# Prompt attention: scores in pairs on the row halves, values turned round on the column halves

## The chip, the cores and the metric

The kernel runs on one NeuronCore of one Trainium2 chip. The metric is the device time of one execution in microseconds (us), lower is better. Durations of single instructions come from one profiled execution. In the profile, PE is TensorE's matmuls, PEld its weight loads, DVE is VectorE, ACT is ScalarE, POOL is GpSimd, and SP the engine that issues most of the transfers; a q behind a name (DVEq) is that engine's sequencer. L348 is line 348 of the kernel.

## The reference

One step of a hybrid decoder layer on a prompt of 1024 tokens and 8 sample tokens, all in float32: sliding-window attention and a Mamba-2 scan side by side, cross-attention into a memory, and a retrieval of experts. The change is in the prompt's sliding-window attention alone. It has 16 query heads in 4 groups, each group with one key head (KV = 4, GROUP = 4, head width 64). Queries go in blocks of 128; a block sees its own 128 keys and the 128 before.

```python
def sink_attention(q, k, v, bias, mask, sinks):
    s = jnp.einsum('...qkgd,...skd->...kgqs', q, k).astype(jnp.float32) * (ATT_HEAD_DIM ** -0.5) + bias
    s = jnp.where(mask, s, -jnp.inf)
    ...
    p = jax.nn.softmax(jnp.concatenate([s, sink], axis=-1), axis=-1)[..., :-1]
    return jnp.einsum('...kgqs,...skd->...qkgd', p.astype(v.dtype), v)
```

Ahead of it stand an RMSNorm and one projection that gives q, k and v; behind it an RMSNorm of the 1024 outputs of a token.

## The kernel before

The kernel is a row of stages, each with a program for every engine and a barrier of all engines at its end (`Stage.__exit__`, lines 126 and 128). The prompt attention, `attention_prompt`, is the first; the sample tokens' attention follows.

The stage goes through 8 tiles of 128 queries. One turn of every engine's loop works on tile t (the back: scores, softmax, values) and, between its parts, on tile t+1 (the front: projection of q, k and v) and on the rows of tile t+2 (the transposes of x). The order in each engine's program is written out by hand, and the engines wait for each other on semaphores; nothing is reordered by a planner. Turns 0, 6 and 7 are written out, 1 to 5 are a loop; turn 6 has no rows to turn and turn 7 has no front.

TensorE's order in a turn is `turn` (from line 383): half a projection (`project`, line 321: four blocks of 128 x 512, each of which shows as two passes in the profile), `scores(t, 0)`, half a projection, `scores(t, 1)`, half, `turn_p(0)`, `scores(2)`, half, `mix(0)`, `turn_p(1)`, `scores(3)`, half, `mix(1)`, `turn_p(2)`, half, `turn_q` (the queries of tile t+1), `mix(2)`, `turn_p(3)`, `turn_k`, `rows`, `mix(3)`.

- `scores(t, g)` (line 348) does the four heads of key head g: 128 queries against 256 keys, contraction over 64. The queries and keys of an even key head lie in partitions 0 to 63, those of an odd one in 64 to 127, so all four matmuls of a group use the same row half of the array.
- VectorE's `softmax_top(t, g)` (lines 616 to 626) adds the bias and finds the maxima; ScalarE's `exponentials` (line 483) makes the probabilities and their sums.
- `turn_p(t, g)` (line 363) transposes them on TensorE (8 transposes), ScalarE's `turned_p` (line 497) copies them out of PSUM.
- `mix(t, g)` (line 377) multiplies by the values: the stationary operand is a head's turned probabilities (128 x 128), the moving one 64 columns of values. Eight matmuls for a group.
- VectorE's `outputs(t, g)` (lines 634 to 639) divides by the sum and writes the rows of `o`; ScalarE squares `o` at the turn's end (line 515), POOL makes the reciprocal root of it (lines 537 to 543), and VectorE's `scaled(t)` (line 647) scales `o` in the next turn, after its second softmax; SP stores that and then loads the x of tile t+3 (`store`, `load`).

ScalarE's order is `exponentials(g)`, the copies of the projected queries (`queries`, line 460, for g < 2), `turned_p(g)`, and for g = 2 the copies of the turned queries (`turned_q`, line 472), after which `exponentials(3)` stands.

Each PSUM bank has a written order of uses (`Fills`): 3 and 4 the scores, 5 and 6 the turned probabilities, 7 the values. A use waits until the one before it in its bank has been read.

Of the kernel before, what the change touches and what calls it, by code (L numbers as in the profile page):

```python
# [137 lines left out]
def attention_prompt(nc, io, psum, shared, w_qkv, w_zx):  # L138
# [6 lines left out]
    ident, bias, sinks, gain = shared["ident"], shared["bias"], shared["sinks"], shared["gain_mix"]  # L145
    with Stage(nc) as stage:
# [23 lines left out]
        o = sb("att_o", [P, D])  # L170
        oms = sb("att_oms", [P, 1])
# [11 lines left out]
        back_fills = Fills(sem, "att_back", order)  # L183

# [24 lines left out]
        mixed = event("att_mixed", KV)  # L209
        o_ready = event("att_o_ready")  # L210
# [80 lines left out]
        def _(pe):  # L291
# [46 lines left out]
            def scores(t, g, first):  # L338
                if g == 0:
                    pe.wait_ge(qT_ready.sem, qT_ready.this(t))  # L340
                    pe.wait_ge(kT_ready.sem, kT_ready.this(t))
                lo, hi = (g % 2) * HD, (g % 2 + 1) * HD
# [8 lines left out]
                if g == KV - 1:  # L351
                    pe.drain()
                    pe.sem_inc(scored.sem, 1)

            def turn_p(t, g, first):

                pe.wait_ge(p_ready.sem, p_ready.this(t, g + 1))
                for h in range(2):
                    out, full = begin(f"t{g}{h}", t)
                    for r in (2 * h, 2 * h + 1):  # L360
                        for part in (1,) if first else (0, 1):
                            at = ((r % 2) * 2 + part) * P
                            ins = nc.tensor.transpose(out[:, at:at + P], logits[:, g % 2, r, part * P:(part + 1) * P], ident[:])
# [4 lines left out]
            def mix(t, g, first):  # L368

                if g == 0:  # L370
                    pe.wait_ge(v_ready.sem, v_ready.this(t))
                pe.wait_ge(pT_ready.sem, pT_ready.this(t, g + 1))
                out, full = begin(f"o{g}", t)
                parts = (1,) if first else (0, 1)
                for r in range(GROUP):
                    for part in parts:
                        ins = nc.tensor.matmul(out[:, r * HD:(r + 1) * HD], pT[:, g % 2, r, part, :], values[:, part, g * HD:(g + 1) * HD],
                                               start=(part == parts[0]), stop=(part == 1))
                ins.then_inc(full, 1)
                pe.drain()  # L380
                pe.sem_inc(mixed.sem, 1)

            def turn(t, u, v, first=False):
# [3 lines left out]
                scores(t, 0, first)  # L387
                if front:
                    project(0, 1, u)
# [28 lines left out]
            for e in (projected, p_turned, mixed, scored):  # L418
# [20 lines left out]
            turn(TILES - 1, None, None)  # L439

        @block.scalar
        def _(act):
# [34 lines left out]
            def exponentials(t, g, first):  # L477

                off = P if first else 0
                act.wait_ge(ntop_ready.sem, ntop_ready.this(t, g + 1))  # L480
                for r in range(GROUP):
                    h = g * GROUP + r
                    nc.scalar.activation(logits[:, g % 2, r, off:2 * P], logits[:, g % 2, r, off:2 * P], ACT.Exp,
# [3494 lines left out]
```

## Time and profile before

| what | value |
|---|---|
| three runs | 4142.16, 4152.98, 4158.61 us (median 4152.98) |
| profiled execution | span 4159.7 us; no other time of it is reported |
| TensorE matmul busy over the span | 3163.9 us (76%) |
| VectorE, ScalarE, POOL busy | 2464.7, 1303.7, 1315.4 us |
| mean granted TensorE clock over the span | 0.872 of 2.4 GHz |
| prompt attention | from the start to the barrier, which lets VectorE go on at 433.9 us |

Shares over the whole span say little here: the later stages have other limits (the chain that ended last is for 24% transfers of expert rows). The change is in the first tenth of the span, and the stretches of that tenth are what to read.

### The profile page before, as it was taken

The page shows a single profiled execution, that of the slowest core. Times are in us where ns is not written, and L with a number is a line of the kernel's source. Part 1 is how long each engine was busy: PE and PEld are TensorE (multiplying, and loading weights), DVE is VectorE, ACT ScalarE, POOL GpSimd, SP SyncE. Part 2 cuts the span into 40 slices and gives each one's busy share as a digit, 9 for nine tenths or more (in the row PEclk, how much of TensorE's full clock was granted, in tenths as well). Part 3 has the DMA queues.
Part 4 walks back from the last instruction along what each step waited for, and adds up shares of the span by engine and source line. Part 5 has one row for each costly group of instructions (what it writes and reads, how often), then busy time and mean ns, then how long its engine had stood idle before and what let it go on. Part 6 is the DMA issues. An engine that isn't in the chain of part 4 may idle for free.

```text
span 4159.7 us, 50954 instructions
## 1 busy us (share of the span) xinstructions
PE 3163.9 (76%) x16163; PEld 1505.8 (36%) x16163; DVE 2464.7 (59%) x5528; ACT 1303.7 (31%) x3922; POOL 1315.4 (32%) x1194
## 2 busy tenths in 40 slices
PE   8998688786877777688687768876698667566665
PEld 4556345434443333334254323422334321122211
DVE  2333456442556788655467884545777754558874
ACT  2333223200233433224244432333323322223331
POOL 0000033200233434234333443344333333434443
PEclk9998799788999989899898889997899878878877
DMA  6100100272999999999999999999999999999997
GB/s 215 41 30 16 61 16 20 77 315 102 386 393 417 416 396 399 371 419 419 413 419 410 407 398 419 414 420 413 403 380 406 386 419 419 413 417 416 418 390 302
DMA packets 250407, 1350.96 MB, mean 325 GB/s; under 512 B 30347, under 2 KB 57812, under 8 KB 116612
## 3 DMA queue, kind: packets, MB, share of 16 engines
q0 software_dynamic: 148608, 1082.20, 63.6%
q1 hardware_dynamic: 100836, 265.79, 17.1%
q8 instruction: 119, 1.95, 0.2%
q14 instruction: 124, 1.02, 0.1%
q10 hardware_dynamic: 720, 0.00, 0.0%
HBM read 1314.46 MB, written 35.60 MB: 325 GB/s over the span
## 4 chain that ended last, share of the span: by engine, by line
DMA 29%; PE 17%; DVE 17%; ACT 5%; issue 4%; DVEq 2%; ACTq 1%; POOL 0%; SPq 0%; POOLq 0%
DMA ex_ring<-in_expert_uv,ex_idx 24%; DVE ex_ring L3427 9%; PE psum L2717 8%; PE psum L2970 4%; ACT ex_diag L3129 2%; PE psum L2693 2%; PE psum L2989 2%; DMA pair_p<-scratch_mixed 1%; DMA ex_chunk<-in_read_wq 1%; DVEq L3430 1%; ACT ex_weight L3124 1%; ACT ex_dots L3120 1%; ACTq L3125 1%; DVE ex_top_at L3322 1%; DVE ex_match L3380 1%
## 5 line engine op out<-in xcount | busy, mean ns | idle before, releaser
L2717 PE MATMUL psum<-ex_ring,ex_diag 64*64 64x512 f32 x8192 | 1229.8, 725 | 716.1 <-ACT ex_diag L3129 703.4
L2634 POOL DMA_INDIRECT ex_ring<-in_expert_uv,ex_idx x1024 | 1161.7, 1134 | 1923.8 <-PE psum L2717 1693.5
L3427 DVE CUSTOM_DVE_ANT_0 ex_ring<-ex_ring,ex_x_rows 128x1024 f32<-128x1024 f32 x1024 | 1247.7, 1225 | 772.2 <-DMA ex_ring<-in_expert_uv,ex_idx 686.8
L2717 PEld LDWEIGHTS psum<-ex_ring,ex_diag 64*64 64x64 f32 x8192 | 300.8, 151 | 1393.5 <-ACT ex_diag L3129 952.4
L3120 ACT ACTIVATE ex_dots<-ex_dots 128x2 f32<-128x2 f32 x512 | 104.1, 203 | 1804.0 <-DVEq L3430 1803.1
L3129 ACT ACTIVATE ex_diag<-ex_unit,ex_weight 128x64 f32<-128x64 f32 x1024 | 300.5, 340 | 36.1 <-issue 1.0
L2693 PE MATMUL psum<-ex_xT,ex_chunk 128*128 128x256 f32 (+2 forms) x1280 | 279.0, 364 | 7.0 <-DMA ex_chunk<-in_route_wq 5.7
L2693 PEld LDWEIGHTS psum<-ex_xT,ex_chunk 128*128 128x128 f32 x1280 | 213.0, 201 | 174.0 <-issue 148.9
L3124 ACT ACTIVATE ex_weight<-ex_gates,ex_dots 128x1 f32<-128x1 f32 x1024 | 245.9, 287 | 36.5 <-issue 1.4
L2970 PE MATMUL psum<-ex_chunk,pair_turned_rows 128*128 128x512 f32 (+1 forms) x512 | 241.3, 609 | 0.2
L1145 PE MATMUL psum<-w_zx,ssd_hT 128*128 128x512 f32 (+1 forms) x480 | 185.3, 543 | 17.8 <-DMA ssd_hT<-scratch_hT 17.4
L321 PE MATMUL psum<-w_qkv,att_hT 128*128 128x512 f32 x384 | 186.7, 634 | 10.4 <-DMA w_qkv<-in_w_in 4.0
L2970 PEld LDWEIGHTS psum<-ex_chunk,pair_turned_rows 128*128 128x128 f32 (+1 forms) x512 | 85.6, 180 | 137.3 <-issue 132.4
L1145 PEld LDWEIGHTS psum<-w_zx,ssd_hT 128*128 128x128 f32 x480 | 86.3, 193 | 114.8 <-issue 96.5
L2989 PE MATMUL psum<-pair_turned_rows,ex_chunk 128*128 128x256 f32 (+1 forms) x512 | 110.4, 369 | 22.5 <-DMA ex_chunk<-in_read_wq 22.5
L3037 PE MATMUL psum<-ex_chunk,pair_turned_rows 128*128 128x512 f32 (+1 forms) x256 | 122.1, 611 | 1.4 <-DMA ex_chunk<-in_w_mo 1.4
L321 PEld LDWEIGHTS psum<-w_qkv,att_hT 128*128 128x128 f32 x384 | 73.4, 200 | 101.1 <-issue 94.0
L2989 PEld LDWEIGHTS psum<-pair_turned_rows,ex_chunk 128*128 128x128 f32 x512 | 89.5, 197 | 52.4 <-DMA ex_chunk<-in_read_wq 24.2
L616 DVE TENSOR_TENSOR att_turned<-psum,bias 128x512 f32<-128x512 f32 (+1 forms) x64 | 41.8, 658 | 99.6 <-PE psum L348 98.6
L3120 ACT ACT_TABLE_LOAD x78 | 100.1, 1283 | 2.0
L537 POOL TENSOR_TENSOR att_ms<-att_ms,att_part 128x1 f32<-128x1 f32 x8 | 1.5, 189 | 301.9 <-ACTq L447 301.9
L3427 DVE DVE_READ_ACCUMULATOR2_ANT ex_dots<- 128x1 f32 x1024 | 84.6, 83 | 0.0
(519 smaller groups left out, 3573.9 us busy)
## 6 DMA issues: line engine op xcount, KB each, us to landing
ex_chunk<-in_route_wq SPq DMA_DIRECT2D x80, 512.0 KB, 8.7
ex_chunk<-in_w_out SPq DMA_DIRECT2D x64, 512.0 KB, 8.0
ex_ring<-in_expert_uv,ex_idx POOLq DMA_INDIRECT x1024, 15.6
ex_chunk<-in_read_wq SPq DMA_DIRECT2D x32, 512.0 KB, 9.0
ex_chunk<-in_w_mo SPq DMA_DIRECT2D x32, 512.0 KB, 8.6
w_zx<-in_w_in SPq DMA_DIRECT2D x1, 10304.0 KB, 34.5
ex_chunk<-in_zx_blocks SPq DMA_DIRECT2D x20, 512.0 KB, 16.0
w_out<-in_w_out SPq DMA_DIRECT2D x2, 4096.0 KB
```

Source lines behind the costliest of these rows:

```text
L321: ins = nc.tensor.matmul(out[:], hT[:, b, :], w_qkv[:, b, c * BANK:(c + 1) * BANK], start=(b == 0), stop=(b == DB - 1))
L1145: ins = nc.tensor.matmul(out[:, 0:n], hT[:, b, :], w_zx[:, b, col:col + n], start=(b == 0), stop=(b == DB - 1))
L2634: nc.gpsimd.indirect_dma_start(out=ring[:, n % RING, :], out_offset=None, in_=io["expert_uv"], in_offset=bass.IndirectOffsetOnAxis(ap=idx[ ...
L2693: ins = nc.tensor.matmul(psum[6 + k % 2][:, 0:n], w[:, b, :], xT[:, b, 0:n], start=(b == 0), stop=(b == DB - 1))
L2717: ins = nc.tensor.matmul(psum[r][c * HP:(c + 1) * HP, :], diag[half, q % 3, s, :], ring[half, n % RING, D + c * BANK:D + (c + 1) * BANK], ...
L2970: ins = nc.tensor.matmul(psum[2 + 2 * a + c][0:n, :], mT[:, b, a * P:a * P + n], w[:, c * BANK:(c + 1) * BANK], start=(b == 0), stop=(b == ...
L2989: ins = nc.tensor.matmul(psum[2 + d % 4][:, 0:columns_of(g)], w[:, b, :], hT[:, b, 0:columns_of(g)], start=(b == 0), stop=(b == DB - 1), s ...
L3037: ins = nc.tensor.matmul(psum[2 + 2 * a + c][0:n, :], oT[:, b, a * P:a * P + n], w[:, c * BANK:(c + 1) * BANK], start=(b == 0), stop=(b == ...
L3120: nc.scalar.activation(dots[:, q % 8, :], dots[:, q % 8, :], ACT.Gelu)
L3124: nc.scalar.activation(weight[:, q % 2, s:s + 1], gates[:, g % 2, a, at:at + 1], ACT.Copy, scale=dots[:, q % 8, s:s + 1])
L3129: ins = nc.scalar.activation(diag[:, q % 3, s, :], unit[:], ACT.Copy, scale=weight[:, q % 2, s:s + 1])
L3427: nc.vector.tensor_tensor_reduce(ring[:, n % RING, 0:D], ring[:, n % RING, 0:D], x_rows[:, tile % 3, :], 1.0, 0.0, ALU.mult, ALU.add, dots ...
```

## The change

Heads are taken in four units instead of four key heads. Unit j belongs to the pair of key heads j // 2 and holds two query heads of each, so its four score matmuls lie half in partitions 0 to 63 and half in 64 to 127. `scores` waits for both banks first and issues the two sides in turn, one to bank 3 and one to bank 4.

`mix` turns its operands round: the stationary operand is 64 columns of values of one key head, the moving one the turned probabilities of two heads (256 columns). The result stands turned round, with head width along the partitions: one key head of the pair in partitions 0 to 63, the other in 64 to 127. Two units fill one bank (o0 or o1 in bank 7). ScalarE copies it to a new buffer oT (`take_oT`), TensorE transposes it back (`turn_back`, four transposes, to b0 or b1, also in bank 7), and VectorE's `outputs` then divides by the sums, eight heads at a time in two instructions. The sums and reciprocals become a part of their own, `totals`. The second half of a tile is turned back in the next turn, so the outputs' square, reciprocal root, scaling, store and the load behind it come later in it. oT lies in a buffer that a later stage uses for 8 partitions, which now takes all 128.

```diff
-        for g in range(KV):
-            order += [(f"s{g}0", 3), (f"s{g}1", 4)]
-        for g in range(KV):
-            order += [(f"t{g}0", 5), (f"t{g}1", 6), (f"o{g}", 7)]
+        for j in range(UNITS):
+            order += [(f"s{j}0", 3), (f"s{j}1", 4), (f"t{j}0", 5), (f"t{j}1", 6)]
+        for pair in range(2):
+            order += [(f"o{pair}", 7), (f"b{pair}", 7)]
...
-                for h in range(2):
-                    out, full = begin(f"s{g}{h}", t)
-                    for r in (2 * h, 2 * h + 1):
-                        at = (r % 2) * 2 * P
-                        ins = nc.tensor.matmul(out[:, at + off:at + 2 * P], qT[lo:hi, 4 * (g // 2) + r, :], kT[lo:hi, g // 2, off:2 * P],
-                                               start=True, stop=True)
-                    ins.then_inc(full, 1)
+                sides = [begin(f"s{j}{e}", t) for e in range(2)]
+                for i in range(2):
+                    for e, (out, full) in enumerate(sides):
+                        rows_of, at = slice(e * HD, (e + 1) * HD), i * 2 * P
+                        ins = nc.tensor.matmul(out[:, at + off:at + 2 * P], qT[rows_of, 4 * (j // 2) + 2 * (j % 2) + i, :],
+                                               kT[rows_of, j // 2, off:2 * P], start=True, stop=True)
+                        if i:
+                            ins.then_inc(full, 1)
...
-                for r in range(GROUP):
-                    for part in parts:
-                        ins = nc.tensor.matmul(out[:, r * HD:(r + 1) * HD], pT[:, g % 2, r, part, :], values[:, part, g * HD:(g + 1) * HD],
-                                               start=(part == parts[0]), stop=(part == 1))
-                ins.then_inc(full, 1)
+                for part in parts:
+                    for e in range(2):
+                        g = 2 * pair + e
+                        nc.tensor.matmul(out[e * HD:(e + 1) * HD, half * 2 * P:(half + 1) * 2 * P], values[:, part, g * HD:(g + 1) * HD],
+                                         pT[:, j % 2, 2 * e:2 * e + 2, part, :], start=(part == parts[0]), stop=(part == 1), skip_group_check=True)
                 pe.drain()
                 pe.sem_inc(mixed.sem, 1)
+                if half:
+                    pe.sem_inc(f.full[bank], 1)
+
+            def turn_back(t, pair):
+
+                pe.wait_ge(oT_ready.sem, oT_ready.this(t, pair + 1))
+                turned(f"b{pair}", t, [oT[:, r, :] for r in range(GROUP)])
+                pe.drain()
+                pe.sem_inc(o_turned.sem, 1)
...
                 scores(t, 0, first)
+                if not first:
+                    turn_back(t - 1, 1)
...
                     turn_q(u)
+                turn_back(t, 0)
                 mix(t, 2, first)
...
+            def take_oT(t, pair):
+
+                act.wait_ge(o_turned.sem, o_turned.this(t, pair) if pair else o_turned.last(t))
+                f, bank, src = fill(f"o{pair}")
+                act.wait_ge(f.full[bank], f.at(f"o{pair}", t))
+                nc.scalar.copy(oT, src[:].rearrange("p (r t) -> p r t", r=GROUP)).then_inc(f.free[bank], 1)
+                act.drain()
+                act.sem_inc(oT_ready.sem, 1)
...
+                for j in range(UNITS):
+                    exponentials(t, j, first)
+                    if j == 1 and not first:
+                        squares_out(t - 1)
+                    if front and j < 2:
+                        queries(j, u)
+                    turned_p(t, j, first)
+                    if j == 2:
+                        take_oT(t, 0)
+                    if front and j == 2:
+                        turned_q(u)
+                if v is not None:
+                    squares(v)
+                take_oT(t, 1)
...
+            def outputs(t, pair):
+
+                src, free = full(f"b{pair}", t)
+                for half in range(2):
+                    j = 2 * pair + half
+                    out = o[:, pair * BANK:(pair + 1) * BANK].rearrange("p (e r d) -> p r e d", e=2, r=GROUP)[:, 2 * half:2 * half + 2]
+                    ins = nc.vector.tensor_tensor(out, src[:].rearrange("p (r e d) -> p r e d", r=GROUP, e=2)[:, 2 * half:2 * half + 2],
+                                                  unit(rtotal, j).rearrange("p e i -> p i e")[:, :, :, None].broadcast_to([P, 2, 2, HD]), ALU.mult)
+                ins.then_inc(free, 1)
...
                 softmax_top(t, 0, first)
+                if not first:
+                    outputs(t - 1, 1)
                 softmax_top(t, 1, first)
+                totals(t, 0)
+                softmax_top(t, 2, first)
+                totals(t, 1)
                 if not first:
                     scaled(t - 1)
-                softmax_top(t, 2, first)
-                outputs(t, 0)
                 softmax_top(t, 3, first)
-                outputs(t, 1)
                 if front:
                     keys_values(u)
-                outputs(t, 2)
+                totals(t, 2)
+                outputs(t, 0)
                 if front:
                     next_keys(u)
                 if v is not None:
                     rows(v)
-                outputs(t, 3)
-                dve.drain()
-                dve.sem_inc(o_ready.sem, 1)
+                totals(t, 3)
```

## Rows read from the trace of the kernel before

**Rows 1.** Busy time by stretch: tiles 1 to 4, tile 4, tile 5, tile 7.

```profile
core 0: us, PE busy (x) PEld busy (x) DVE busy (x) ACT busy (x) POOL busy (x), PEclk, DMA share, GB/s
87.50:289.10 201.60, 184.75 (x776) 115.11 (x776) 76.68 (x177) 72.36 (x217) 7.83 (x24) 0.94 0.09 31
238.30:289.10 50.80, 46.63 (x194) 28.36 (x194) 19.11 (x44) 17.96 (x55) 1.96 (x6) 0.94 0.07 22
289.10:336.80 47.70, 43.66 (x194) 27.31 (x194) 19.16 (x44) 17.92 (x54) 1.96 (x6) 1.00 0.09 32
383.80:426.00 42.20, 36.62 (x128) 30.02 (x128) 16.36 (x40) 14.89 (x47) 0.98 (x3) 0.50 0.03 13
```

**Rows 2.** TensorE's timeline, tile 5: start, length, line, count, [idle before <-releaser].

```profile
289.16 3.69 PE L321 MATMUL psum<-w_qkv,att_hT 128*128 128x512 f32 x8 [0.72 <-issue]
292.79 1.99 PE L348 MATMUL psum<-att_kT,att_qT 64*128 64x256 f32 x8
...
310.53 1.90 PE L377 MATMUL psum<-att_values,att_turned 128*128 128x64 f32 x16
312.68 1.07 PE L363 MATMUL psum<-ident,att_turned 128*128 128x128 f32 x8 [0.26 <-issue]
313.99 1.99 PE L348 MATMUL psum<-att_kT,att_qT 64*128 64x256 f32 x8 [0.24 <-issue]
...
326.97 1.09 PE L301 MATMUL psum<-ident,att_q 128*128 128x128 f32 x8 [0.33 <-issue]
327.89 1.90 PE L377 MATMUL psum<-att_values,att_turned 128*128 128x64 f32 x16
331.17 1.09 PE L363 MATMUL psum<-ident,att_turned 128*128 128x128 f32 x8 [1.38 <-ACTq L487]
...
334.38 1.97 PE L377 MATMUL psum<-att_values,att_turned 128*128 128x64 f32 x16 [0.25 <-issue]
336.83 3.67 PE L321 MATMUL psum<-w_qkv,att_hT 128*128 128x512 f32 x8 [0.49 <-issue]
```

**Rows 3.** Tile 5 by form: count, busy us, mean ns, idle before.

```profile
L348 PE MATMUL psum<-att_kT,att_qT 64*128 64x256 f32 x32 | 8.0, 389 | 0.5 <-issue 0.5
```

**Rows 4.** ScalarE's timeline, tile 5.

```profile
310.73 0.84 ACT L460 ACTIVATE att_q<-psum,att_rstd 128x256 f32<-128x256 f32 x2 [2.82 <-PE psum L321]
...
327.65 1.08 ACT L472 ACTIVATE att_qT<-psum 128x512 f32<-128x512 f32 x2 [4.09 <-PE psum L301]
...
336.89 1.06 ACT L515 ACTIVATE att_junk<-att_o 128x1024 f32<-128x1024 f32 x1 [2.57 <-DVEq L669]
```

**Rows 5.** VectorE's timeline, end of tile 5.

```profile
326.67 0.75 DVE L585 TENSOR_SCALAR att_kv<-psum,att_rstd 128x512 f32<-128x512 f32 x1 [4.70 <-PE psum L321]
...
329.83 0.42 DVE L639 TENSOR_TENSOR att_o<-psum,att_rtotal 128x256 f32<-128x256 f32 x1 [1.85 <-PE psum L377]
...
333.73 1.52 DVE L576 TENSOR_TENSOR att_hT<-psum,gains 128x512 f32<-128x512 f32 x2 [0.32 <-PE psum L301]
```

**Rows 6.** VectorE's timeline, first work behind the stage's barrier.

```profile
433.91 0.27 DVE L881 MEMSET sat_q_heads<- 128x256 f32 x1 [4.91 <-PEq L128]
```

**Rows 7.** TensorE's timeline in two later stages: quarters, and four column strips.

```profile
3002.50 1.95 PE L2717 MATMUL psum<-ex_ring,ex_diag 64*64 64x512 f32 x16
...
465.38 0.63 PE L849 MATMUL psum<-sat_v_cache,sat_pT 128*16 128x256 f32 x8
```

**Rows 8.** TensorE's weight loads for the column strips.

```profile
465.38 0.13 PEld L849 LDWEIGHTS psum<-sat_v_cache,sat_pT 128*16 128x16 f32 x8 [0.33 <-issue]
```

**Rows 9.** TensorE's timeline, tile 0.

```profile
50.84 1.16 PE L348 MATMUL psum<-att_kT,att_qT 64*128 64x128 f32 x8
```

**Rows 10.** TensorE's timeline, tile 7.

```profile
412.17 1.94 PE L363 MATMUL psum<-ident,att_turned 128*128 128x128 f32 x8 [0.26 <-issue]
414.82 3.68 PE L377 MATMUL psum<-att_values,att_turned 128*128 128x64 f32 x16 [0.71 <-ACTq L499]
```

**Rows 11.** TensorE's timeline, end of tile 3 and start of tile 4.

```profile
233.92 3.65 PE L377 MATMUL psum<-att_values,att_turned 128*128 128x64 f32 x16 [0.25 <-issue]
238.28 6.69 PE L321 MATMUL psum<-w_qkv,att_hT 128*128 128x512 f32 x8 [0.72 <-issue]
```

More of the change, by code:

```diff
@@ L439, in _ @@
             turn(TILES - 1, None, None)
+            turn_back(TILES - 1, 1)
         @block.scalar
@@ L488, in exponentials, with turned_p @@
                 act.sem_inc(p_ready.sem, 1)
-            def turned_p(t, g, first):
-                act.wait_ge(mixed.sem, mixed.this(t, g - 1) if g >= 2 else mixed.last(t))
+            def turned_p(t, j, first):
+                act.wait_ge(mixed.sem, mixed.this(t, j - 1) if j >= 2 else mixed.last(t))
                 for h in range(2):
-                    f, bank, src = fill(f"t{g}{h}")
-                    act.wait_ge(f.full[bank], f.at(f"t{g}{h}", t))
+                    f, bank, src = fill(f"t{j}{h}")
+                    act.wait_ge(f.full[bank], f.at(f"t{j}{h}", t))
                     keys = slice(1, 2) if first else slice(0, 2)
-                    nc.scalar.copy(pT[:, g % 2, 2 * h:2 * h + 2, keys, :],
+                    nc.scalar.copy(pT[:, j % 2, 2 * h:2 * h + 2, keys, :],
                                    src[:].rearrange("p (r k t) -> p r k t", r=2, k=2)[:, :, keys, :]).then_inc(f.free[bank], 1)
@@ L500, in turned_p, with squares_out @@
                 act.sem_inc(pT_ready.sem, 1)
-            def turn(t, u, v, first=False):
-                front = u is not None
-                for g in range(KV):
-                    exponentials(t, g, first)
-                    if front and g < 2:
-                        queries(g, u)
-                    turned_p(t, g, first)
-                    if front and g == 2:
-                        turned_q(u)
-                if v is not None:
-                    squares(v)
+            def take_oT(t, pair):
[5 more added lines that the diff above has]
+                act.sem_inc(oT_ready.sem, 1)
+            def squares_out(t):
                 act.wait_ge(o_ready.sem, o_ready.this(t))
@@ L517, in turn @@
                 act.sem_inc(oms_ready.sem, 1)
-            for e in (ms_ready, q_ready, qT_ready, p_ready, pT_ready, oms_ready):
+            def turn(t, u, v, first=False):
+                front = u is not None
+                for j in range(UNITS):
[12 more added lines that the diff above has]
+                take_oT(t, 1)
+            for e in (ms_ready, q_ready, qT_ready, p_ready, pT_ready, oms_ready, oT_ready):
                 act.sem_inc(e.sem, 1)
@@ L608, in next_values, with softmax_top @@
                 dve.sem_inc(v_ready.sem, 1)
-            def softmax_top(t, g, first):
+            def softmax_top(t, j, first):
                 off = P if first else 0
-                dve.wait_ge(p_turned.sem, p_turned.this(t, g - 1) if g >= 2 else p_turned.last(t))
-                for h in range(2):
-                    src, free = full(f"s{g}{h}", t)
-                    nc.vector.tensor_tensor(logits[:, g % 2, 2 * h:2 * h + 2, off:2 * P],
+                dve.wait_ge(p_turned.sem, p_turned.this(t, j - 1) if j >= 2 else p_turned.last(t))
+                for e in range(2):
+                    h = 8 * (j // 2) + 4 * e + 2 * (j % 2)
+                    src, free = full(f"s{j}{e}", t)
+                    nc.vector.tensor_tensor(logits[:, j % 2, 2 * e:2 * e + 2, off:2 * P],
@@ L637, in outputs @@
                 dve.drain()
[L638 to L641 removed]
+            def outputs(t, pair):
[6 more added lines that the diff above has]
+                ins.then_inc(free, 1)
+                if pair:
+                    dve.drain()
+                    dve.sem_inc(o_ready.sem, 1)
             def scaled(t):
@@ L699, in _ @@
             turn(TILES - 1, None, None)
+            outputs(TILES - 1, 1)
             scaled(TILES - 1)
```

75 lines of the change are left out of this document (41 added, 34 removed).

## The prediction

> **What bounds the kernel now.** First the table of stretches in the prompt attention [rows 1]. At the full clock a query tile lasts 47.7 us; TensorE is busy 43.7 of them, VectorE 19.2 and ScalarE 17.9. The stage is bound by TensorE, and the other two matter only where TensorE waits for one of them. Second, TensorE's timeline of that tile [rows 2]: six half projections (3.6 us each, eight passes of 512 columns), and between them four score groups (L348), four turns of the probabilities (L363) and four value groups (L377). Nearly every row begins where the one before ends; the one long wait is 1.38 us ahead of the last turn of probabilities, for ScalarE's exponentials. Third, the same tile by form, and ScalarE's and VectorE's timelines in it [rows 3 to 5]. Fourth, the end of the stage [rows 6]: VectorE's first work of the next stage waits at a barrier of all engines (L128), so what the stage saves moves everything behind it by as much.
>
> I name the parts of a tile by their functions: scores(j), turn_p(j), mix(j), j = 0 to 3.
>
> **The change, part by part.**
>
> *Scores.* A group is 8 passes of 256 columns in 1.99 us; less the last one's own length, 0.39, their starts lie 0.23 apart [rows 2, 3]. The 8 passes stay, but alternate between the array's row halves. The attention stage has no two passes at once. The nearest row is L2717 [rows 7]: 16 passes of 512 columns on quarters of the array, some of which share columns and differ in rows, take 1.95 us; the full array needs 3.69 for 8, so almost four run at a time. I take two at a time here: four starts fewer, -0.9 us a group, from 1.99 to 1.07. Ends: 0 (no overlap) and -1.0 (half). Four groups: **-3.6**.
>
> *Values.* Before: 16 passes of 64 columns on the full array, 1.90 us. After: 8 passes of 256 columns, each against 64 stationary columns, alternating between column halves. One after another they would cost what scores cost, 1.99, so the gain hangs wholly on the overlap. The nearest row is L849 [rows 7]: 8 passes of 256 columns on four column strips in 0.63 us, about three at a time. With two at a time 1.0, and 0.15 for entering another division of the array (between none and 0.39, a pass's length): I take **-0.75** a group, ends +0.1 and -0.9. VectorE's and ScalarE's work on probabilities is as long as before, with the heads in another order: 0.
>
> A rule of the Trainium skill speaks against this: "TensorE: Matmul & The Clock Gate", Part 3, says that a weight load overlaps matmuls in flight only if it goes to other row groups. Both column halves use all rows, so by it the halves would stay in series and the values gain nothing; that is rival 2. The trace disagrees so far: L849's 8 loads are done in 0.13 us, while its matmuls run for 0.63 [rows 7, 8], and its strips share all rows too.
>
> *Turning back.* New: 4 transposes for each half of the heads, twice a tile. The 8 transposes of queries take 0.92 us to the next start (326.97 to 327.89), so 0.46; the drain and wait behind turn_p leave 1.31 between its start and the next for 8 passes (312.68 to 313.99), so 0.4 more [rows 2]: **0.85** us each. The one for the second half of tile t-1 stands behind scores(0) of tile t and is paid in full. The ScalarE copy that it needs (0.54; two in 1.08 at 327.65 [rows 4]) is hidden under the projection ahead of it, 3.63.
>
> *From turn_q to turn_p(3).* This stretch is ScalarE's: turn_q (326.97), ScalarE's two copies (327.65), four exponentials, turn_p(3) at 331.17 [rows 2, 4]. It stays 4.2 us whatever TensorE does inside, so mix(2)'s saving is lost here, and the other turn_back is free as long as it fits. It brings a new wait: bank 7 holds the values of both halves and both turned results, so mix(2) waits until VectorE has emptied the first turned result. Its queue: turn_q until 327.89, transposes until 328.35, 0.3 to VectorE, two products of 0.42 until 329.5 [rows 5], mix(2) with its drain 1.3, until 330.8. That leaves 0.4. VectorE is free by then (keys and values at 326.67, 0.75; sums about 0.4). Behind mix(2) stand turn_p(3), turn_k and the next rows, so each us beyond the 0.4 costs a us a tile. Value **0**, ends 0 and +1.
>
> *The square of the outputs* (1.06 us at 336.89) moves from the tile's end to behind the next tile's second exponentials. There ScalarE idles 2.82 us ahead of the query copies [rows 4]: hidden, 0. The scaling on VectorE, the store, and the load of x behind it on SP's queue come some 8 us later in the tile; TensorE reads x only 4 us before the tile's end, and the DMA engines are at 0.09 [rows 1]: 0. Uncovered, each would cost its own length, 1 to 4 us a tile. The scaling reads what POOL makes of the square; that too ends before scores(3).
>
> *mix(3)* has the next projection behind it (334.38, 336.83): **-0.75**. The projection also waits for VectorE's transposed rows, done at 335.25 [rows 5]; the saving fits.
>
> Sum of a tile: -3.6 - 2 x 0.75 + 0.85 + 0 - 0.75 = **-5.0 us**; tiles 1 to 6: **-30**. Tile 0 has half the keys (8 score passes of 128 columns in 1.16 us [rows 9]) and no tile before it to turn back: -4 x 0.45 - 3 x 0.4 = **-3**.
>
> *Tile 7* has no projections to hide anything and runs at the lower of the clock's two levels (granted 0.50 [rows 1]), where passes take twice as long: value group 3.68 us [rows 10], scores as much. scores(0) is ready 1.7 sooner, but VectorE now gets both its halves at once where one half was done under the other: -0.9. scores(2), scores(3) and four mixes: 6 x -1.7, of which ScalarE gives back about 0.2: -10. Added: ScalarE's copy, 4 transposes (half of 1.94) and VectorE's products ahead of mix(2), where 2.65 lies between the starts of turn_p(2) and mix(2) now: +3; the same behind mix(3), ahead of the last square: +2.4. Together **-5.5**, ends -9 and 0.
>
> *The clock.* Tiles 1 to 4 take 201.6 us at a granted 0.94, 10.8 more than four at the full clock [rows 1]. Tile 4, at 50.8, shows where: the mix(3) ahead of it took 3.65 instead of 1.97, its first projection 6.69 instead of 3.69 [rows 2, 11]. TensorE had fallen from 2.4 to 1.2 GHz at the tile's end, after the turned queries, the wait and the turned probabilities. The new tile end has shorter value groups and one more wait. If each of six tiles pays 3.1, that is 18.6, +8; if none does, -11. I take **+4**.
>
> Sum: -30 - 3 - 5.5 + 4 = **-34.5 us**. The profiled execution has a span of 4159.7 and no other time is reported for it; it lies 6.7 above the median of the runs, 4152.98. So 4125 for an execution like it, and **4119** for the median (-0.8%).
>
> The skill's "TensorEngine Tiling (Array Packing)", Key Properties, says that a change of tiling mode drains TensorE, and the value groups now have a mode of their own. If each entry cost the whole 0.39 of a pass, that would be 1 us more a tile, and 4126; no row here shows a column half entered from the full array.
>
> **The rivals.**
> 1. *The tile's end costs the clock more often.* For: the value groups there halve, and a wait is added. Against: tile 5 with the same 1.38 us wait stays at 1.00. If each of seven ends costs what that ahead of tile 4 did (3.0 + 1.7 + 0.5 in the transposes), 36 against 11 now is +25, and with the forecast's sum without its +4 that is -13.5: 4139.
> 2. *One kind of half does not overlap* (the rule above, for columns). Against: [rows 7]. Columns in series: 6 x 2.25 + 1.2 + 7 lost, 4141. Rows in series: 6 x 3.6 + 1.8 + 5, 4147.
> 3. *Slower: TensorE stays at the lower level through a good part of each tile*, as its stretches between projections get lighter. A first projection at that level costs 3 us more. The gain of 38.5 is used up when six tiles each run about 6.4 longer, two of six projections at 6.69; with four of six (+12 a tile, +72) the kernel takes 4186. For: tile 7 at 0.50. Against: tile 7 has no projections, and these stay, 22 us of a tile and evenly spread.
> 4. *The bank 7 wait outlasts its cover.* 1 us a tile: +6, 4125; it decides nothing alone.
>
> **How the numbers follow.** The three runs lie 0.4% apart, and a measurement of this kernel tells about 0.5%, 20.8 us, from no change. Forecast 0.60; rival 1 0.17; rival 2 0.10; rival 3 0.06; rival 4 0.07. Faster by over 0.5% (below 4132): the forecast less its weak side, most of rival 4, a little of rival 1: 0.66. Same: 0.28. Slower: 0.06. Low end: no tile end at the lower level (-38.5 - 11): 4103. High end: rivals 1 and 2, up to 4147.
>
> **What would show it.** A tile at full clock lasts 42.7 us instead of 47.7; score and value groups last about 1.1; turn_q to turn_p(3) is still 4.2, with about 1 us of wait ahead of mix(2) and less ahead of turn_p(3). It is wrong if the passes of two halves start 0.23 apart one after the other, if turn_p(3) comes later than 4.2 after turn_q, or if first projections of 5 to 7 us stand in most tiles.

## The result, and the profile after

The changed kernel takes 4098.07 us (median of four executions, 4096.39 to 4112.63) beside 4155.8 for the kernel before on the same chip: ratio 0.9866, interval 0.9843 to 0.9888, so by the ratio 55.7 us less (the two medians lie 57.7 apart). The forecast was 4119 in 4103 to 4147. The direction held; the time lies 5 us below the low end, so the prediction was wrong in size.

The profiled execution took 4112.63 us, span 4110.9, the longest of the four. The first lines of its page, span and TensorE's busy time over it:

```profile
span 4110.9 us, 50741 instructions
PE 3098.2 (75%) x15987; PEld 1433.4 (35%) x15987; DVE 2457.8 (60%) x5528; ACT 1313.5 (32%) x3938; POOL 1317.7 (32%) x1194
```

Where the time went, from the starts of each tile's first half projection in TensorE's timelines (the last row but one ends where TensorE reaches the barrier):

| part | before | after | measured | forecast |
|---|---|---|---|---|
| start to tile 0 | 44.7 | 45.8 | +1.1 | 0 |
| tile 0 | 42.8 | 41.3 | -1.6 | -3 |
| tiles 1 to 6 | 296.3 | 257.7 | -38.6 | -30 and +4 |
| tile 7 to the barrier | 49.1 | 34.4 | -14.7 | -5.5 |
| barrier to the end | 3726.7 | 3731.7 | +5.0 | 0 |

The stage is 53.8 us shorter, and the kernel gains nothing elsewhere. The code behind the barrier took 3713 to 3732 us in the profiles of all the kernels below, so +5.0 is scatter between executions.

The same table of stretches as [rows 1], of after: tiles 1 to 4, one tile of them, tile 7 to the barrier. Columns as there; the granted clock is the third number from the end.

```profile
87.00:260.20 173.20, 153.46 (x680) 79.34 (x681) 74.18 (x177) 77.09 (x225) 7.86 (x24) 1.00 0.11 37
216.90:260.20 43.30, 38.36 (x170) 19.84 (x171) 18.69 (x45) 19.23 (x57) 1.96 (x6) 1.00 0.10 36
344.70:379.10 34.40, 16.39 (x108) 10.54 (x108) 17.01 (x41) 16.85 (x51) 1.96 (x6) 0.86 0.10 39
```

Tiles 1 to 4 lost 28.4 us (201.6 to 173.2) at a granted 1.00 instead of 0.94, and tile 7 ran at 0.86 where it had stood at 0.50. TensorE's timeline of a tile's end, the tile behind it, and tile 7:

```profile
207.73 1.09 PE L312 MATMUL psum<-ident,att_q 128*128 128x128 f32 x8 [0.33 <-issue]
208.65 0.60 PE L312 MATMUL psum<-ident,sample_zx 128*128 128x128 f32 x4
210.19 1.08 PE L393 MATMUL psum<-att_turned,att_values 128*64 128x256 f32 x8 [0.94 <-DVE att_o L691]
211.93 1.09 PE L375 MATMUL psum<-ident,att_turned 128*128 128x128 f32 x8 [0.65 <-ACTq L515]
...
214.97 1.08 PE L393 MATMUL psum<-att_turned,att_values 128*64 128x256 f32 x8
216.91 3.69 PE L332 MATMUL psum<-w_qkv,att_hT 128*128 128x512 f32 x8 [0.85 <-DVEq L623]
220.53 1.14 PE L359 MATMUL psum<-att_kT,att_qT 64*128 64x256 f32 x8
221.60 0.66 PE L312 MATMUL psum<-ident,sample_zx 128*128 128x128 f32 x4
222.36 3.69 PE L332 MATMUL psum<-w_qkv,att_hT 128*128 128x512 f32 x8
...
230.59 1.04 PE L375 MATMUL psum<-ident,att_turned 128*128 128x128 f32 x8
232.00 1.13 PE L359 MATMUL psum<-att_kT,att_qT 64*128 64x256 f32 x8 [0.38 <-issue]
233.07 3.70 PE L332 MATMUL psum<-w_qkv,att_hT 128*128 128x512 f32 x8
236.70 1.08 PE L393 MATMUL psum<-att_turned,att_values 128*64 128x256 f32 x8
238.03 1.06 PE L375 MATMUL psum<-ident,att_turned 128*128 128x128 f32 x8 [0.24 <-issue]
239.44 1.14 PE L359 MATMUL psum<-att_kT,att_qT 64*128 64x256 f32 x8 [0.35 <-issue]
240.69 3.70 PE L332 MATMUL psum<-w_qkv,att_hT 128*128 128x512 f32 x8
...
344.74 1.13 PE L359 MATMUL psum<-att_kT,att_qT 64*128 64x256 f32 x8 [0.50 <-issue]
...
352.75 2.08 PE L359 MATMUL psum<-att_kT,att_qT 64*128 64x256 f32 x8 [0.25 <-issue]
354.76 1.57 PE L393 MATMUL psum<-att_turned,att_values 128*64 128x256 f32 x8
...
365.03 1.08 PE L393 MATMUL psum<-att_turned,att_values 128*64 128x256 f32 x8 [0.94 <-DVE att_o L691]
```

The tile is read like [rows 2]; the rows on sample_zx are the turning back, as oT lies in that buffer. A score group (L359) lasts 1.14, a value group (L393) 1.08. The one wait of 1.38 has become two, 0.94 ahead of mix(2), for VectorE's products from the first turned result, and 0.65 ahead of turn_p(3), for ScalarE. The first projection (216.91) is at full speed as at every end from tile 0 to tile 5, where [rows 11] show 6.69 behind a value group of 3.65; it now waits 0.85 for VectorE. In tile 7 the first score group is still fast, at 352.75 and 354.76 two groups run low for a moment, and at 365.03 the value group is back at 1.08, where [rows 10] show 3.68.

VectorE's timeline, the two products behind the first turned result, and its first work behind the barrier, which answers [rows 6]:

```profile
209.29 0.76 DVE L691 TENSOR_TENSOR att_o<-psum,att_rtotal 128x256 f32<-128x256 f32 x2 [0.55 <-PE psum L312]
...
380.07 0.27 DVE L938 MEMSET sat_q_heads<- 128x256 f32 x1 [4.90 <-PEq L128]
```

433.9 has become 380.1.

### The profile page after: what moved, and what is told of

The parts are those of the page before. It is cut to its first block, busy times and chain, and to the rows that moved or that the text cites. A ratio compares the mean times of both kernels' runs of the same rounds, so it can differ in the third digit from the quotient of the medians.

```text
span 4110.9 us, 50741 instructions
## 1 busy us (share of the span) xinstructions
PE 3098.2 (75%) x15987; PEld 1433.4 (35%) x15987; DVE 2457.8 (60%) x5528; ACT 1313.5 (32%) x3938; POOL 1317.7 (32%) x1194
## 4 chain that ended last, share of the span: by engine, by line
DMA 29%; DVE 17%; PE 17%; ACT 5%; issue 4%; DVEq 3%; ACTq 1%; POOL 0%; SPq 0%; POOLq 0%
DMA ex_ring<-in_expert_uv,ex_idx 25%; DVE ex_ring L3484 9%; PE psum L2774 7%; PE psum L3027 4%; ACT ex_diag L3186 2%; PE psum L3046 2%; PE psum L2750 1%; DMA pair_p<-scratch_mixed 1%; DMA ex_chunk<-in_read_wq 1%; DVEq L3487 1%; ACT ex_weight L3181 1%; ACT ex_dots L3177 1%; DVE ex_top_at L3379 1%; ACTq L3182 1%; PE psum L3094 1%
## 5 line engine op out<-in xcount | busy, mean ns | idle before, releaser
L511 ACT ACTIVATE att_turned<-att_turned,att_ntop 128x256 f32<-128x256 f32 (+1 forms) x128 | 61.7, 483 | 67.3 <-DVEq L673 63.7
```

## The experiments

Two questions. First, is the gain in passes from two halves at work at once, and does the order in which they are issued matter? Second, why did TensorE's clock no longer fall at the ends of the tiles? Three theories for that: the long wait, which the change cuts in two (theory A of the expectations); the value groups with what belongs to them (form theory or theory B); the tile itself, which became shorter, so that its pauses lie closer together (theory C). The chance theory says that the falls have no cause in the kernel. A tile's end counts as fallen where a group from turn_p(3) to the first half projection behind it ran at the lower level (turned probabilities of 1.3 to 2 instead of 1.1, transposed rows of 1.8 to 1.9 instead of 1.34, a projection of 5.2 to 6.8 instead of 3.7).

Each was timed beside the kernel before on the same chip. Tiles 1 to 4 and tile 7 (to the barrier) are from the profiled execution, with their granted clocks:

| kernel | ratio, interval | tiles 1 to 4 | fallen, ends of tiles 1 to 5 | tile 7 |
|---|---|---|---|---|
| before |  | 201.6 (0.94) | 2 | 49.1 (0.50) |
| the same again (e1) | 0.9996, 0.9984 to 1.0008 | 200.2 (0.95) | 3 | 49.1 (0.50) |
| after | 0.9866, 0.9843 to 0.9888 | 173.2 (1.00) | 0 | 34.4 (0.86) |
| the same again (e9) | 0.9854, 0.9837 to 0.9872 | 173.2 (1.00) | 0 | 34.4 (0.86) |
| scores one side first (e2) | 0.9857, 0.9832 to 0.9883 | 173.2 (1.00) | 0 | 37.5 (0.70) |
| values one half first (e4) | 0.9860, 0.9836 to 0.9884 | 173.2 (1.00) | 0 | 35.9 (0.79) |
| scores part alone (e3) | 0.9928, 0.9906 to 0.9950 | 189.8 (0.93) | 5 | 34.6 (0.75) |
| values part alone (e7) | 0.9958, 0.9941 to 0.9974 | 192.3 (1.00) | 0 | 40.0 (0.80) |
| before, wait filled (e5) | 0.9947, 0.9931 to 0.9964 | 194.2 (0.99) | 1 | 47.3 (0.57) |
| scores alone, wait filled (e10) | 0.9896, 0.9880 to 0.9913 | 181.4 (0.99) | 1 | 44.0 (0.53) |
| after, wait of 2.91 (e6) | 0.9920, 0.9904 to 0.9937 | 192.2 (0.92) | 5 | 36.4 (0.83) |
| after, wait of 1.78 (e11) | 0.9880, 0.9861 to 0.9900 | 178.8 (0.99) | 1 | 40.1 (0.59) |
| after, reordered (e8) | 0.9842, 0.9825 to 0.9858 | 169.9 (1.00) | 0 | 36.5 (0.78) |

**The kernel before, again (e1).** No edit.

> The kernel before, once more, to see whether the tile ends at which TensorE fell to 1.2 GHz are the same ones. Form theory (the value groups of 64 columns leave TensorE too light at the tile's end): again most of tiles 1 to 4 cost 2 to 3 us more than 47.7, their sum near 201 us, and tile 7 runs at a granted clock near 0.5. Chance theory (where the fall comes depends on nothing in the kernel but its start): other tiles than in the first profile, the sum of tiles 1 to 4 anywhere from 191 to 204. Time 4153 us by both.

TensorE's timeline at the end of a tile that was not among the fallen ones in the first profile:

```profile
179.14 1.17 PE L363 MATMUL psum<-ident,att_turned 128*128 128x128 f32 x8 [1.38 <-ACTq L487]
...
183.18 3.65 PE L377 MATMUL psum<-att_values,att_turned 128*128 128x64 f32 x16 [0.26 <-issue]
187.56 6.72 PE L321 MATMUL psum<-w_qkv,att_hT 128*128 128x512 f32 x8 [0.73 <-issue]
```

The turned probabilities behind the wait are still near full speed, the value group and the projection behind them at half of it. Here the ends of tiles 1, 2 and 5 fell, in the first profile those of 1 and 3; tiles 1 to 4 took 200.2 beside 201.6. The places change and the loss stays: five of ten ends, not an accident of one execution.

**Order of issue, scores (e2) and values (e4).**

```diff
-                for i in range(2):
-                    for e, (out, full) in enumerate(sides):
+                for e, (out, full) in enumerate(sides):
+                    for i in range(2):
```

> The changed kernel with the four score matmuls of a unit issued one row half after the other instead of alternating; the values as in the changed kernel. If the alternating order makes the overlap: score groups of 1.7 to 2.0 us instead of 1.13, tiles at full clock of 46 to 46.5 instead of 43.3, 4115 to 4120 us. If the array overlaps the halves whatever the order: no change, 4098. Clock: form theory, no tile end at 1.2 GHz, tile 7 warm, as in the changed kernel; chance theory, some tile ends fall and cost 2 to 3 us each.

```diff
-                for part in parts:
-                    for e in range(2):
+                for e in range(2):
+                    for part in parts:
```

> The changed kernel with the value matmuls of a unit issued one column half after the other. If the order makes the overlap: value groups of 1.7 to 2.0 us instead of 1.08, tiles of 45 to 46 us, 4110 to 4115. If not: 4098. Clock: form theory, no tile end at 1.2 GHz, since the passes of 256 columns stay; chance theory, some fall.

TensorE's timelines of both, e2 first:

```profile
180.32 1.14 PE L359 MATMUL psum<-att_kT,att_qT 64*128 64x256 f32 x8
181.39 3.70 PE L332 MATMUL psum<-w_qkv,att_hT 128*128 128x512 f32 x8
```

```profile
188.88 1.09 PE L393 MATMUL psum<-att_turned,att_values 128*64 128x256 f32 x8
```

1.14 and 1.08 to 1.09, as with the halves in turn, and both kernels are as fast as after. In e2's trace the eight starts come in four pairs, at 180.32, 180.64, 180.85 and 181.07. If a matmul could start only once those ahead of it had started, the second half's first pass would have stood behind the first half's fourth, 3 x 0.23 in, and its own fourth would have ended 3 x 0.23 and 0.39 later [rows 2, 3]: 1.8 us a group. That is not what happened: four passes for one half of the array did not hold up the four for the other.

**Each part alone.** e3 is the kernel before with `scores`, `softmax_top` and the order of heads of after, and the value groups of before on those heads (the outputs follow that order):

```diff
-                        ins = nc.tensor.matmul(out[:, r * HD:(r + 1) * HD], pT[:, g % 2, r, part, :], values[:, part, g * HD:(g + 1) * HD],
+                        ins = nc.tensor.matmul(out[:, r * HD:(r + 1) * HD], pT[:, g % 2, r, part, :], values[:, part, (2 * (g // 2) + r // 2) * HD:(2 * (g // 2) + r // 2 + 1) * HD],
```

> The kernel before with the scores in alternating row halves alone (heads in the changed kernel's units); value groups of 64 columns on the full array, no turning back, the tile's end in the old order. Tile at full clock 47.7 - 4 x 0.9 = 44.1. Form theory: the tile ends still fall to 1.2 GHz as often as before and tile 7 runs at 0.5, so only the scores' gain shows: 4125 to 4130 us. Chance theory, or scores as the cause of the better clock: no or few falls, 4100 to 4110.

TensorE's timeline of the scores alone, at the end of a tile:

```profile
219.50 1.10 PE L372 MATMUL psum<-ident,att_turned 128*128 128x128 f32 x8 [1.38 <-ACTq L496]
...
225.44 5.39 PE L329 MATMUL psum<-w_qkv,att_hT 128*128 128x512 f32 x8 [0.78 <-issue]
```

The 1.38 of wait is back and all five ends fell, four into the projection and one (tile 2's) only as far as the transposed rows, at a cost of 1.0. A tile without a fall lasts 44.75, 2.9 less than before. Tiles 1 to 4 take 189.8, 10.8 more than four such tiles, as before [rows 1]: what the clock took, it takes still.

e7 is after with the second side's scores behind a drain of the first's, so that only the values part of the change is left:

```diff
-                for i in range(2):
-                    for e, (out, full) in enumerate(sides):
+                for e, (out, full) in enumerate(sides):
+                    for i in range(2):
                         ...
+                    if e == 0:
+                        pe.drain()
```

> The changed kernel with a drain of TensorE between the two row halves of every score unit, so that they cannot overlap; values as in the changed kernel, so it is the values' part of the change alone. Score groups of about 2.3 us instead of 1.13, tiles of 47.5 to 48.5 us at full clock, as long as before the change. Theory B: no tile end falls to 1.2 GHz although the tile is as long as before; 4130 us. Theory C (the falls went because the tile got shorter): falls as before, 4140 to 4150.

TensorE's timeline of the values part alone, and its stretch of tiles 1 to 4:

```profile
162.74 2.33 PE L359 MATMUL psum<-att_kT,att_qT 64*128 64x256 f32 x8 [0.38 <-issue]
...
184.65 3.70 PE L332 MATMUL psum<-w_qkv,att_hT 128*128 128x512 f32 x8 [0.86 <-DVEq L625]
```

```profile
88.50:280.80 192.30, 171.11 (x681) 89.28 (x681) 76.21 (x179) 77.11 (x225) 7.91 (x25) 1.00 0.10 33
```

The drain between the halves makes a score group 2.33, so this tile lasts 48.1, 0.4 more than the 47.7 of before. Its stage is 17.7 us shorter all the same: no end fell, tiles 1 to 4 lost 9.3, at a longer tile and a granted 1.00, and tile 7 lost 9.1 at 0.80 for 0.50. That throws out the third theory, since a tile as long as before keeps the clock. It also shows that the clock at the tile ends comes with the values part (the cut of the wait included), not with the scores. Alone the two are worth -0.72% (e3) and -0.42%, together -1.34% to -1.46%; e7's score groups, at 2.33, are 1.4 us a tile dearer than those of before.

**The wait.** Two idle matmuls that nobody reads, put into the wait of 1.38 (e5 in before, e10 in the scores alone):

```diff
+                if front:
+                    pe.wait_ge(back_fills.free[3], back_fills.at("s00", t + 1))
+                    for n in (BANK, 2 * P):
+                        nc.tensor.matmul(psum[3][:, 0:n], ident[:], w_qkv[:, 0, 0:n], start=True, stop=True)
                 turn_p(t, 3, first)
```

> The kernel before, with the 1.38 us wait ahead of turn_p(3) filled by two idle matmuls (512 and 256 columns, identity against weights, result unused). Theory A (TensorE falls to 1.2 GHz because of the wait): the falls at the tile ends go, tiles 1 to 4 take about 191 us instead of 201, the kernel about 11 us less than before (0.25%). Theory B (it falls because of the value groups of 64 columns): falls at about four of six tile ends as before, tiles 1 to 4 about 200 us, same time as before within 5 us.

TensorE's timeline of e5 at a tile's end:

```profile
225.29 1.55 PE L411 MATMUL psum<-w_qkv,ident 128*128 128x512 f32 x4 [0.25 <-issue]
226.68 1.04 PE L363 MATMUL psum<-ident,att_turned 128*128 128x128 f32 x8
...
232.50 3.70 PE L321 MATMUL psum<-w_qkv,att_hT 128*128 128x512 f32 x8 [0.72 <-issue]
```

Idle work makes the kernel before 0.5% faster: the tile is 0.4 us longer (48.1), but only one of five ends falls. In the profiled execution the stage ends 11.2 us sooner (421.7 beside 432.9), about half of the 22 us that the ratio gives; no run shows where the rest comes from.

> The kernel before with the scores in alternating row halves (as in the run of the scores alone) and the wait ahead of turn_p(3) filled by two idle matmuls. Theory A (the wait makes TensorE fall): falls at no more than one of six tile ends where the scores alone had five, tiles 1 to 4 at 178 to 180 us instead of 189.8, the kernel 10 to 15 us faster than with the scores alone: ratio 0.989 to 0.990. Theory B (the value groups of 64 columns do): falls stay, ratio 0.993.

The same in the scores alone: five fallen ends become one, tiles 1 to 4 go from 189.8 to 181.4 (the kernel from 0.9928 to 0.9896, by intervals that overlap a little). Of the 8.2 that these tiles still take more than after's, 6.5 are 4 x (44.92 - 43.3), the values part's saving at full clock and 0.17 a tile for the idle matmuls, and 1.7 the one end that fell.

The other way round, idle copies of ScalarE that lengthen the wait in the changed kernel, two (e6) and one (e11):

```diff
+                    if front and j == 3:
+                        for _ in range(2):
+                            nc.scalar.activation(junk[:], bias[:, 0:4, :].rearrange("p h k -> p (h k)"), ACT.Copy)
+                            act.drain()
                     exponentials(t, j, first)
```

> The changed kernel with two idle ScalarE copies of 1.06 us ahead of the last exponentials of each tile but the last, so that TensorE's wait ahead of turn_p(3) grows from 0.65 to about 2.9 us. Each tile 2.2 us longer at the full clock: 45.5, and 4098 + 15 = 4113. Theory A: falls come back at most tile ends, each 2 to 3 us more: 4125 to 4135. Theory B: no falls, 4113.

TensorE's timeline of e6 at a tile's end:

```profile
226.84 1.97 PE L375 MATMUL psum<-ident,att_turned 128*128 128x128 f32 x8 [2.91 <-ACTq L515]
...
231.53 1.64 PE L393 MATMUL psum<-att_turned,att_values 128*64 128x256 f32 x8
234.03 3.70 PE L332 MATMUL psum<-w_qkv,att_hT 128*128 128x512 f32 x8 [0.85 <-issue]
```

Behind 2.91 of wait the turned probabilities take 1.97, and TensorE is back at full speed by the projection. Every end falls. The tile lasts 47.7: 43.3, the 2.26 added to the wait, and 2.1 of clock. So falls can be brought back in the changed kernel by a wait alone. They are not quite those of before: here TensorE is low straight behind the wait and back by the projection, there it fell later and the projection was low.

> The changed kernel with one idle ScalarE copy ahead of the last exponentials, so that the wait ahead of turn_p(3) is about 1.8 us, longer than the 1.38 at which the kernel before fell at four ends of six. If the length of the wait alone decides: falls at most tile ends, tiles of 46 to 48 us instead of 44.4, 4115 to 4122. If the value groups of 256 columns help as well: falls at few ends or none, tiles of 44.4, 4106.

TensorE's timeline of e11 at a tile's end:

```profile
212.61 1.08 PE L393 MATMUL psum<-att_turned,att_values 128*64 128x256 f32 x8 [0.94 <-DVE att_o L695]
...
215.47 1.09 PE L375 MATMUL psum<-ident,att_turned 128*128 128x128 f32 x8 [1.78 <-ACTq L515]
...
220.44 3.69 PE L332 MATMUL psum<-w_qkv,att_hT 128*128 128x512 f32 x8 [0.85 <-DVEq L627]
```

With 1.78 ahead of turn_p(3), more than the 1.38 of before, and 0.94 ahead of mix(2) besides, one end of five fell, where before had five of ten and the scores alone five of five. The end of tile 6 fell as well and tile 7 took 40.1, so the kernel's 4114.6 lies just under what was expected if the length alone decides; it is the single ends that speak against that. So the length of that wait does not decide alone; with the turned value groups and the turn back around it, TensorE bore more waiting.

**Both new waits taken away (e8).** In TensorE's order turn_back(t, 0) stands ahead of the turned queries, in ScalarE's exponentials(3) ahead of the copies of the turned queries, in VectorE's the first outputs ahead of keys and values:

```diff
+                turn_back(t, 0)
                 if front:
                     turn_q(u)
-                turn_back(t, 0)
                 mix(t, 2, first)
```

> The changed kernel with the first turn_back ahead of turn_q, the last exponentials ahead of the copies of the turned queries on ScalarE, and the first outputs ahead of the keys and values on VectorE. If ScalarE's chain behind turn_q and the bank 7 wait were what holds the tile's end: both waits (0.94 and 0.65) go and the next projection starts 1.5 to 2 us earlier, tiles of about 41.5 us, 4085 to 4090. If VectorE's transposed rows hold the projection: a gain under 1 us a tile, 4092 to 4098.

```profile
203.44 1.09 PE L312 MATMUL psum<-ident,att_q 128*128 128x128 f32 x8 [0.38 <-issue]
204.45 1.08 PE L393 MATMUL psum<-att_turned,att_values 128*64 128x256 f32 x8
205.87 1.07 PE L375 MATMUL psum<-ident,att_turned 128*128 128x128 f32 x8 [0.33 <-issue]
...
208.88 1.08 PE L393 MATMUL psum<-att_turned,att_values 128*64 128x256 f32 x8
210.82 3.70 PE L332 MATMUL psum<-w_qkv,att_hT 128*128 128x512 f32 x8 [0.85 <-DVEq L626]
```

TensorE's timeline of the tile's end: nothing waits from the turned queries to the turned probabilities. Of the 1.6 us of waits a tile gains 0.8 (42.45); the projection still waits 0.85 for VectorE's transposed rows. Over the kernel, its 0.9842 cannot be told from after's 0.9866 and 0.9854.

**After, again (e9).** No edit.

> The changed kernel once more. If the missing falls at its tile ends were luck, one or more of the six full tiles now takes 45 to 47 us; if they come from its order of work, all six stay at 43.0 to 43.3 and tiles 1 to 4 at 173. Ratio 0.9866 as at first.

The ends of tiles 1 to 6 are at full speed again: over tiles 1 to 5 of after, e9, e2, e4 and e8, kernels whose tile ends are those of after or have shorter waits, 0 fell of 25. The end of tile 0, with half the keys, is not among them: in after and in e9 its transposed rows took 1.92 and its last value group 1.05 and 1.00, where e2 and e4 show 1.34 and 0.65.

## Why the prediction was wrong, step by step

*What failed: the clock.* The term "I take +4" stood between -11 and +8, and its low end is what came. Tiles 1 to 4 gave back the whole 10.8 that [rows 1] show, and the end of tile 6 another 1.3: -12 where +4 was taken, 16 us of the 19 between forecast and measurement of the stage (tile 7 adds 9.2, and 6.1 go the other way: 3.6 of the tile's terms, 1.4 in tile 0, 1.1 ahead of it). The low end of 4103 already held this -11; what carried the time below it was tile 7. The reasoning was that shorter value groups and one more wait make the fall more likely; rival 1, with 0.17, said the same and more strongly. e5, e10 and e6 show that the wait has a part in it: filled, 2 of 10 ends fell where 10 of 15 had (before, e1, e3); lengthened to 2.91, all did. Yet with both, 0 of 10 ends fell (after, e9). What was overlooked is that the change takes the longest wait of the tile's end apart, which the prediction had itself worked out ("about 1 us of wait ahead of mix(2) and less ahead of turn_p(3)"), but priced only as time and not for the clock; whether that or the value groups keep the clock up is left open below. The case of [rows 2], where the same 1.38 us did no harm at tile 5, was no evidence against the wait as a cause: with five of ten ends fallen in e1 and the first profile, one end that kept the clock says little.

*What failed with it: tile 7.* The step "runs at the lower of the clock's two levels" carried the low clock over from [rows 1]. In after TensorE arrives at full speed (344.74 above), and from a short fall (352.75) it comes back without any projection (365.03). So 34.4 came where the forecast's own sum gives 43.6: 9.2 us. Of the table's rows, the five whose tile 7 stands at 0.59 or less took 40.1 to 49.1 for it, the eight from 0.70 up 34.4 to 40.0. Why the clock is higher in after's tile 7 stays open. The level at which TensorE enters does not decide it: in before and e1 it had fallen at the end of tile 6 (a value group of 3.23 at 380.35) and stayed low, but e3 and e6 entered low as well and came back, and e5 and e10 entered at full speed, fell behind a wait and stayed low. TensorE's value groups of e3, then of e10, the last of tile 6 and one late in tile 7 (1.97 or 2.00 is full speed):

```profile
364.10 3.68 PE L386 MATMUL psum<-att_values,att_turned 128*128 128x64 f32 x16
...
384.63 1.97 PE L386 MATMUL psum<-att_values,att_turned 128*128 128x64 f32 x16 [0.26 <-issue]
```

```profile
352.40 2.00 PE L386 MATMUL psum<-att_values,att_turned 128*128 128x64 f32 x16
...
380.68 3.68 PE L386 MATMUL psum<-att_values,att_turned 128*128 128x64 f32 x16 [0.71 <-ACTq L512]
```

These two have one and the same program in tile 7 (the idle matmuls of e10 stand only in the turns ahead of it), with the value groups of before, and it took 34.6 and 44.0. So its time can differ by 9 us with nothing in its program changed. After and e9 agree on 34.4, and the eight kernels with turned value groups lie between 34.4 and 40.1, the five others between 34.6 and 49.1.

*Held, with two terms too large: the tile.* By starts of TensorE's rows, tile 5 of before against the tile of after shown above:

| term | forecast | measured | from |
|---|---|---|---|
| four score groups | -3.6 | -3.15 | -0.85 twice (1.92 to 1.07 to the next start), -0.71 and -0.74 behind turn_p |
| mix(0), mix(1) | -1.5 | -1.51 | 2.15 to 1.33, 2.16 to 1.47 |
| second half turned back | +0.85 | +0.76 | 221.60 to 222.36 |
| turned queries to turn_p(3) | 0 | 0.0 | 207.73 to 211.93, the 4.2 of before |
| mix(3) | -0.75 | -0.50 | 2.45 to 1.94 |
| sum | -5.0 | -4.4 | 47.67 to 43.29 |

The score groups overlap as forecast, but the term took the old group's length, 1.99, where the next start came after 1.92, and overlooked that the gap behind turn_p would grow from 0.24 to 0.35 and more. mix(3)'s saving does not all fit, as the projection now waits 0.85 for VectorE. Over tiles 1 to 6 that is 3.6 us of 30. Tile 0 saved 1.6 of 3; its first projection runs at the lower level in both kernels (6.2 and 6.75).

*Held: both kinds of halves overlap.* A value group lasts 1.08 where as many passes of that length in series took 1.99 [rows 2], so rival 2 is out. TensorE's weight loads of the value group at 236.70:

```profile
236.70 0.63 PEld L393 LDWEIGHTS psum<-att_turned,att_values 128*64 128x64 f32 x8 [0.76 <-issue]
```

The Trainium skill ("TensorE: Matmul & The Clock Gate", Part 3, the mechanism) says that weight loads overlap matmuls in flight only in other row groups; the column halves share all rows, and the trace disagrees, as the eight loads are done in 0.63 and their matmuls run for 1.08. The same section of the Trainium skill says that matmuls start and end strictly in program order; by that, as estimated above, groups of e2 and e4 would take 1.8, and they measured 1.14 and 1.08 to 1.09.

*Held: no dear entry into a column half.* From the start of the projection ahead of mix(0) to mix(0) it is 3.63 in after (233.07 to 236.70) and 3.54 in before: 0.09 more. The Trainium skill's "TensorEngine Tiling (Array Packing)", Key Properties, speaks of a drain on each change of mode; it would be in this 0.09 and the longer gaps, and not the 0.39 that the prediction weighed.

*Held: bank 7.* 0.94 of new wait ahead of mix(2) where "about 1 us" was forecast, inside ScalarE's stretch; rival 4 is out.

*Rival 3* (TensorE low through a good part of each tile) is refuted in tiles 1 to 4 by 1.00.

*Still open.* Why most ends keep the clock at 1.78 us of wait, and with it which property of the values part protects the clock: the value groups themselves, the four transposes ahead of the wait, or the wait in two pieces. e11 against e3 speaks against the length of the one wait alone; no run separates the three. The idle matmuls of e5 and e10 both shorten a pause and add work, and no run separates these either. Nor does a run show what sets the clock in tile 7.

## What to carry to other kernels

Where the granted clock of a stretch is below 1.00, price an edit twice: by its passes, and by what it does to the longest pause of TensorE ahead of the place where the clock falls; a few idle matmuls in that pause are a cheap test (e5: a stage 11.2 us shorter). The clock level of a stage in the trace before is not to be carried over to the stage after: tile 7 went from 0.50 to 0.86, and one program of it took 34.6 and 44.0 (e3, e10). Matmuls that fill half the array, in rows or in columns, are worth pairing with others on the other half; within the groups of four here either order of issue gave the same time.

## What the runs showed of the hardware

- TensorE ran passes of both column halves at once, as it did on row halves: 1.08 us for 8 passes of 256 columns, 1.14 on rows, 1.99 in series.
- The order of issue between the halves made no difference: 1.14 on rows and 1.08 to 1.09 on columns either way.
- TensorE's clock fell from 2.4 to 1.2 GHz at half the tile ends with no pause above 1.38 us, and which ends fell changed between executions (1 and 3; 1, 2 and 5) while tiles 1 to 4 stayed within 1.4 us of each other.
- One fall could cost more than the scores' whole saving in a tile (2.9): at the end shown of e1 the value group 1.7 and the projection 3.0. The one of e11 cost 1.3 (a tile of 45.66 beside 44.38).
- TensorE came back to full speed in tile 7 without a projection (after at 365.03, e3 at 384.63), and with the same program stayed low there in another kernel's execution (e10).
